# Compressed attention and block choice of a two-layer trunk: three stages put into one, four heads at a time made sixteen

### Which function is being tuned?

```python
def compress(t, pe, w1, w2):
    blocks = t[:, :, cidx] + pe.astype(f32)
    blocks = blocks.reshape(Bn, C_KV_HEADS, n_cmp, CMP_LEN * HEAD_DIM)
    return jax.nn.silu(blocks @ w1.astype(f32)) @ w2.astype(f32)

k_cmp = rms_norm(compress(kc, cmp_pe[0], cmp_w1[0], cmp_w2[0]), k_gain[0])
v_cmp = compress(vc, cmp_pe[1], cmp_w1[1], cmp_w2[1])
dist_c = (pos[:, None] - cidx[:, -1][None, :]).astype(f32)
s_c = (jnp.einsum('bgjtd,bgnd->bgjtn', q, k_cmp) * scale - slopes[None, :, :, None, None] * dist_c)
s_c = jnp.where(dist_c >= 0, s_c, -jnp.inf)
m_c = jnp.max(s_c, axis=-1, keepdims=True)
e_c = jnp.exp(s_c - jnp.where(jnp.isfinite(m_c), m_c, 0.0))
l_c = jnp.sum(e_c, axis=-1, keepdims=True)
p_c = e_c / jnp.where(l_c > 0, l_c, 1.0)
o_cmp = jnp.einsum('bgjtn,bgnd->bgjtd', p_c, v_cmp)
importance = jnp.einsum('bgjtn,nm->bgtm', p_c, overlap)
score = jnp.where(blk[None, :] > cur, -jnp.inf, jnp.where(forced, jnp.inf, importance))
top_s, top_i = lax.top_k(score, n_top)
```

### What was edited?

The three stages become one, `compress_select_stage`, and it comes before the stages that make the masks of the attention. Keys, values and first weights are laid on 128 partitions: the upper 64 rows hold the same tokens 16 later, so that one matmul does two of the 32 steps. Keys and values are therefore read twice. The position encoding goes in as two further columns of the windows. Keys and values of the compression are put twice into block-diagonal tiles `kcp` and `vcp`, so that one matmul does a pair of heads. All 16 heads of a tile of 128 queries are one unit, 8 in all, and the order of work among the engines stays: scores two ahead, values one behind. The distance bias with its mask is made on GpSimd, tile by tile, and added on VectorE. The exponential is written over the scores. Loads of keys, of values and of queries have semaphores of their own. The choice is transposed at the end of the same stage, for the upper half of the tokens.

The diff is cut to its core: the parts of the new stage follow one another as loads, GpSimd, TensorE, ScalarE, VectorE. What is left out there, the norm of the keys and the setting up of `force`, does what it did before.

```diff
-def compress_stage(nc, kvT, pe, w1, w2, k_gain, gate_cols, kcT, vc, gates, ident):
...
-def select_stage(nc, qT, kcT, vc, gates, sel, mixed, ident):
...
-def transposed_selection_stage(nc, sel, selT, ident):
...
+def compress_select_stage(nc, kvT, pe, w1, w2, k_gain, gate_cols, qT, gates, selT, mixed, ident, slopes):
+    G, J = KV_HEADS, GROUP
+    HALF = CMP_LEN // 2
+    COLS = G * SEQ
+    NW = G * CMP_PAD
+    PAIRS = C_HEADS // 2
+    FIRST = TOPN * SLC // P
...
+        t_in = st.sb("t_in", [P, 2, COLS + 2 * HALF])
+        w1s = st.sb("w1s", [P, 2, HALF, CMP_HIDDEN])
...
+        kcp = st.sb("kcp", [P, G, P])
+        vcp = st.sb("vcp", [P, G, P])
+        q = st.sb("q", [P, PAIRS, SEQ])
...
+        s, pn = (st.sb(x, [P, 2, C_HEADS, CMP_PAD]) for x in ("s", "pn"))
+        pt = st.sb("pt", [P, 2, PAIRS, P])
...
+        ps_s = st.ps("ps_s", [P, 2, 2 * BANK])
+        ps_t = st.ps("ps_t", [P, 2, BANK])
+        ps_o = st.ps("ps_o", [P, 2, BANK])
...
+            for v, done in ((0, k_in), (1, v_in)):
+                kv = kvT[v * G:(v + 1) * G, 0:HD, :].rearrange("g r t -> r g t")
+                to = t_in[:, v, 0:COLS].rearrange("p (g t) -> p g t", g=G)
+                wv = w1[v, :, :].rearrange("(e l d) h -> e d l h", e=2, d=HD)
+                for half in range(2):
+                    rows = slice(half * HD, half * HD + HD)
+                    sp.dma_start(w1s[rows, v, :, :], wv[half]).then_inc(done, 16)
+                    sp.dma_start(to[rows, :, 0:SEQ - half * HALF], kv[:, :, half * HALF:SEQ]).then_inc(done, 16)
...
+            for n in range(2):
+                tok = slice(n * BANK, (n + 1) * BANK)
+                for half in range(2):
+                    of = qT[:, 0:HD, tok].rearrange("(j e) r t -> e r j t", e=2)[half]
+                    sp.dma_start(q[half * HD:half * HD + HD, :, tok], of).then_inc(q_in[n], 16)
...
+            def make_bias(i):
+                if i >= 2:
+                    pool.wait_ge(biased, i - 1)
+                nc.gpsimd.iota(dist_i[:, i % 2, :], pattern=[[-CMP_STRIDE, CMP_PAD]], base=i * P - (CMP_LEN - 1),
+                               channel_multiplier=1).then_inc(dist_done, 1)
+                pool.wait_ge(dist_done, 2 * i + 1)
+                nc.gpsimd.tensor_copy(dist[:, i % 2, :], dist_i[:, i % 2, :]).then_inc(dist_done, 1)
+                pool.wait_ge(dist_done, 2 * i + 2)
+                nc.gpsimd.tensor_tensor(bias[:, i % 2, :, :],
+                                        dist[:, i % 2, :].rearrange("p (o n) -> p o n", o=1).to_broadcast([P, C_HEADS, CMP_PAD]),
+                                        bcast(nslope[:].rearrange("p (h o) -> p h o", o=1), CMP_PAD), ALU.mult).then_inc(bias_step, 1)
+                pool.wait_ge(bias_step, i + 1)
+                nc.gpsimd.affine_select(out=bias[:, i % 2, :, :], in_=bias[:, i % 2, :, :], compare_op=ALU.is_ge, fill=NEG,
+                                        base=i * P - (CMP_LEN - 1), pattern=[[0, C_HEADS], [-CMP_STRIDE, CMP_PAD]],
+                                        channel_multiplier=1).then_inc(bias_done, 1)
...
+            for v in range(2):
+                ins = nc.tensor.transpose(ps_t[:, 1, v * HALF:(v + 1) * HALF], pes[:, v, :, :].rearrange("l e d -> l (e d)"),
+                                          ident[0:HALF, 0:HALF])
+            ins.then_inc(peT_ready, 1)
...
+            te.wait_ge(tail_set, 2)
+            te.wait_ge(peT_done, 1)
+            for v, done in ((0, k_in), (1, v_in)):
+                te.wait_ge(done, 64)
+                for l in range(HALF):
+                    windows = t_in[:, v, l:l + CMP_STRIDE * (NW + 1) + 1:CMP_STRIDE]
+                    ins = nc.tensor.matmul(ps_s[:, 0, v * BANK:v * BANK + NW + 2], w1s[:, v, l, :], windows, start=l == 0,
+                                           stop=l == HALF - 1)
+                ins.then_inc(hid_ready, 1)
+            te.wait_ge(w2_in, 16)
+            te.wait_ge(hid_done, 1)
+            for g in range(G):
+                ins = nc.tensor.matmul(ps_o[0:CMP_PAD, 0, g * HD:(g + 1) * HD], hid_k[:, g, :], w2s[:, 0, :], start=True, stop=True)
+            ins.then_inc(c_ready, 1)
+            te.wait_ge(hid_done, 2)
+            for g in range(G):
+                ins = nc.tensor.matmul(ps_o[:, 1, g * HD:(g + 1) * HD], hid_v[:, g, :, :].rearrange("p e n -> p (e n)"), w2s[:, 1, :],
+                                       start=True, stop=True)
+            ins.then_inc(c_ready, 1)
+            te.wait_ge(ktok_done, 1)
+            for g in range(G):
+                ins = nc.tensor.transpose(ps_t[:, 0, g * CMP_PAD:(g + 1) * CMP_PAD], ktok[:, g, :, :].rearrange("p e d -> p (e d)"),
+                                          ident[0:CMP_PAD, 0:CMP_PAD])
+            ins.then_inc(ktr_ready, 1)
+            te.wait_ge(kcp_done, 2)
+            def scores(i):
+                if i % 4 == 0:
+                    te.wait_ge(q_in[i // 4], 32)
+                if i >= 2:
+                    te.wait_ge(biased, i - 1)
+                for m in range(PAIRS):
+                    ins = nc.tensor.matmul(ps_s[:, i % 2, m * P:(m + 1) * P], q[:, m, i * P:(i + 1) * P], kcp[:, m // 2, :],
+                                           start=True, stop=True)
+                ins.then_inc(s_done, 1)
+            def transposes(i):
+                te.wait_ge(pn_done, i + 1)
+                if i:
+                    te.wait_ge(pt_done, i)
+                rows = pn[:, i % 2, :, :].rearrange("p (m e) n -> p m (e n)", e=2)
+                for m in range(PAIRS):
+                    ins = nc.tensor.transpose(ps_t[:, m // 4, (m % 4) * P:(m % 4 + 1) * P], rows[:, m, :], ident[:])
+                ins.then_inc(t_done, 1)
+            def values(i):
+                te.wait_ge(pt_done, i + 1)
+                if i == 0:
+                    te.wait_ge(vcp_done, 2)
+                else:
+                    te.wait_ge(o_taken, i)
+                for m in range(PAIRS):
+                    ins = nc.tensor.matmul(ps_o[:, m // 4, (m % 4) * P:(m % 4 + 1) * P], pt[:, i % 2, m, :], vcp[:, m // 2, :],
+                                           start=True, stop=True)
+                ins.then_inc(o_done, 1)
+            scores(0)
+            scores(1)
+            for i in range(TT):
+                transposes(i)
+                if i:
+                    values(i - 1)
+                if i + 2 < TT:
+                    scores(i + 2)
+            values(TT - 1)
...
+            te.wait_ge(biased, TT)
+            te.wait_ge(sel_done, TT - FIRST)
+            for i in range(FIRST, TT):
+                ins = nc.tensor.transpose(ps_s[0:G * N_SLC, 0, (i - FIRST) * P:(i - FIRST + 1) * P],
+                                          sel[:, i - FIRST, :, :].rearrange("p g n -> p (g n)"), ident[:])
+            ins.then_inc(selT_ready, 1)
...
+            act.wait_ge(peT_ready, 1)
+            nc.scalar.activation(t_in[:, :, COLS:COLS + HALF], ps_t[:, 1, 0:2 * HALF].rearrange("p (v l) -> p v l", v=2), ACT.Copy)\
+                .then_inc(peT_done, 1)
+            for v in range(2):
+                act.wait_ge(hid_ready, v + 1)
+                nc.scalar.activation(pb[:, v:v + 1], ps_s[:, 0, v * BANK + NW:v * BANK + NW + 1], ACT.Copy).then_inc(pb_done, 1)
+                act.wait_ge(pb_done, v + 1)
+                of = ps_s[:, 0, v * BANK:v * BANK + NW]
+                if v == 0:
...
+            def exps(i):
+                act.wait_ge(top1_done, i + 1)
+                for h in range(C_HEADS):
+                    ins = nc.scalar.activation(s[:, i % 2, h, :], s[:, i % 2, h, :], ACT.Exp, bias=top1[:, i % 2, h:h + 1],
+                                               accum_out=rowsum[:, i % 2, h:h + 1])
+                ins.then_inc(e_done, 1)
+            def take(i):
+                act.wait_ge(t_done, i + 1)
+                if i >= 2:
+                    act.wait_ge(o_done, i - 1)
+                nc.scalar.activation(pt[:, i % 2, :, :], ps_t[:].rearrange("p b (m c) -> p (b m) c", c=P), ACT.Copy).then_inc(pt_done, 1)
+            for i in range(TT + 1):
+                if i < TT:
+                    exps(i)
+                if i:
+                    take(i - 1)
...
+            def maxima(i):
+                dve.wait_ge(s_done, i + 1)
+                dve.wait_ge(bias_done, i + 1)
+                if i >= 2:
+                    dve.wait_ge(pn_done, i - 1)
+                nc.vector.tensor_tensor(s[:, i % 2, :, :], ps_s[:, i % 2, :].rearrange("p (h n) -> p h n", n=CMP_PAD),
+                                        bias[:, i % 2, :, :], ALU.add).then_inc(biased, 1)
+                dve.wait_ge(biased, i + 1)
+                nc.vector.tensor_reduce(top1[:, i % 2, :], s[:, i % 2, :, :], AX.X, ALU.max, negate=True).then_inc(top1_done, 1)
+            def normalize(i):
+                at = 2 * i
+                dve.wait_ge(e_done, i + 1)
+                nc.vector.reciprocal(rl[:, i % 2, :], rowsum[:, i % 2, :]).then_inc(link, 1)
```

(172 more changed lines are left out.)

246 lines of the change are left out of this document (22 added, 224 removed).

### What did one profiled run look like?

One profiled execution on the slowest core, in us unless ns is written; L12 is line 12 of the kernel. 1 busy time (PEld: TensorE's weight loads), 2 busy tenths in 40 slices (PEclk: granted clock), 3 DMA queues, 4 the chain that ended last, 5 costly groups with the idle time before them and its releaser, 6 DMA issues. The chain is left out here.

```text
span 4011.1 us, 46382 instructions
## 1 busy us (share of the span) xinstructions
PE 3463.5 (86%) x17061; PEld 2898.9 (72%) x17061; DVE 1654.7 (41%) x3187; ACT 1222.4 (30%) x2492; POOL 118.3 (3%) x152
## 2 busy tenths in 40 slices
PE   5997673776889999997996877699999879999998
PEld 4886563665778888886886666588788668888887
DVE  3133784445223232324430044588788332323323
ACT  3233332333122121223331132466566222221211
POOL 0000000000000000000000000111111000000000
PEclk8998786888999999998995555899999989999999
DMA  3344001332022121212733000321120111212112
GB/s 116 100 106 113 16 6 40 68 64 67 6 63 74 58 70 57 74 45 62 175 91 66 22 22 0 65 62 32 33 63 1 42 48 53 74 53 79 63 59 84
DMA packets 262495, 239.79 MB, mean 60 GB/s; under 512 B 41928, under 2 KB 203720, under 8 KB 262280
## 3 DMA queue, kind: packets, MB, share of 16 engines
q1 hardware_dynamic: 262200, 236.67, 22.1%
q0 software_dynamic: 80, 0.26, 0.1%
HBM read 191.58 MB, written 45.29 MB: 59 GB/s over the span
## 5 line engine op out<-in xcount | busy, mean ns | idle before, releaser
L498 PE MATMUL ffn_acc<-ffn_hT_hi,ffn_w_hi 128*128 128x512 f32 x1408 | 435.9, 391 | 17.5 <-DVE ffn_w_lo L579 17.5
L498 PE MATMUL ffn_acc<-ffn_hT_lo,ffn_w_hi 128*128 128x512 f32 x1408 | 435.3, 390 | 0.0
L498 PE MATMUL ffn_acc<-ffn_hT_hi,ffn_w_lo 128*128 128x512 f32 x1408 | 434.8, 390 | 0.0
L579 DVE TENSOR_TENSOR ffn_w_lo<-ffn_raw,ffn_w_hi 128x1024 fp32r<-128x1024 f32 x88 | 107.9, 1226 | 738.5 <-ACT ffn_w_hi L538 738.5
L1153 PE MATMUL in_acc<-in_w_hi,hT_hi 128*128 128x512 f32 (+1 forms) x832 | 330.4, 397 | 14.8 <-DVE in_w_lo L1233 14.8
L1637 ACT ACTIVATE at_pr<-at_ps_s 128x512 f32<-128x512 f32 x480 | 224.2, 467 | 335.2 <-PE at_ps_s L1570 332.8
L1155 PE MATMUL in_acc<-in_w_hi,hT_lo 128*128 128x512 f32 (+1 forms) x832 | 325.6, 391 | 0.0
L1154 PE MATMUL in_acc<-in_w_lo,hT_hi 128*128 128x512 f32 (+1 forms) x832 | 324.9, 391 | 0.0
L538 ACT ACTIVATE ffn_w_hi<-ffn_raw 128x1024 fp32r<-128x1024 f32 x88 | 93.3, 1060 | 750.1 <-PE ffn_acc L498 737.2
L1696 DVE TENSOR_TENSOR at_p_lo<-at_pr,at_p_hi 128x512 fp32r<-128x512 f32 x480 | 273.0, 586 | 110.2 <-ACT at_p_hi L1644 109.7
L498 PEld LDWEIGHTS ffn_acc<-ffn_hT_hi,ffn_w_hi 128*128 128x128 f32 x1408 | 265.4, 189 | 73.1 <-DVE ffn_w_lo L579 18.1
(11 more groups left out here) (307 smaller groups left out, 6090.8 us busy)
## 6 DMA issues: line engine op xcount, KB each, us to landing
ffn_d_raw<-in_ffn_w_down SPq DMA_DIRECT2D x176, 256.0 KB, 2.8
ffn_raw<-in_ffn_w_gate SPq DMA_DIRECT2D x44, 512.0 KB
ffn_raw<-in_ffn_w_up SPq DMA_DIRECT2D x44, 512.0 KB
in_raw<-in_hy_w_in SPq DMA_DIRECT2D x56, 256.0 KB
proj<-in_nat SPq DMA_DIRECT2D x40, 256.0 KB, 2.1
in_raw<-in_nsa_w_in SPq DMA_DIRECT2D x40, 256.0 KB
sel_q<-q1T SPq DMA_DIRECT2D x16, 264.0 KB
at_qa<-q1T_hi SPq DMA_DIRECT2D x16, 264.0 KB
```

What stands on the lines that cost most here:

```text
L498: ins = nc.tensor.matmul(acc[:, m, half, :], w[:, m, k, :], h[:, k, half * HALF:(half + 1) * HALF], start=k == 0 and w is w_hi and h is hT ...
```

### What were the times without the change?

| | |
|---|---|
| time, median of 3 (lowest to highest) | 4008.18 us (4007.93 to 4010.99) |
| the profiled execution: time, span | 4013.12 us, 4011.1 us |
| busy: PE, PEld, DVE, ACT, POOL | 86%, 72%, 41%, 30%, 3% of the span |
| mean granted TensorE clock | 0.897 |
| DMA | 239.79 MB, mean 60 GB/s |

### What did the forecast say?

The prediction took the stage to be bound by latency, no single engine setting the time. Gains of 55 to 60 us before the first score and 110 in the loop, together 165 to 175, gave 3838 us, range 3810 to 3870.

### Faster or slower?

Change in run time: -4.7%.

The kernel takes 3820.47 us (median of 4 runs, 3818.27 to 3824.24) instead of 4009.59: the ratio is 0.9527, with a 95% interval of 0.951 to 0.9543. That is 189 us less. The profiled execution of the kernel after has a span of 3818.7 us.

The account below looks back on a forecast made before the run.

Parts of the forecast that it names:

- the mechanism: Compression and selection stage: bound by latency, no single engine setting the time; removed, halved and grouped work shortens it, 165 to 175 us.
- Pairs: Loop: a window record of 252 columns cost 0.43 us, so one of 128 should cost 0.22; 16 per tile, 3.4 us.
- The loop with its end: From first score to stage end: 108 us plus 7 for the transposed choice and its store, 115 instead of 225.7.
- The terms that the prediction names: Loop, per tile: scores 3.4 us, values as much, transposes about 2, two vector passes of 1.23 each, normalising 1.75; sum given 13.5.
- its 108 us: Loop: 8 tiles at 13.5 us each, said to come to 108 us with fill and drain.
- Normalising: Loop, vector work after the exponentials: 1.75 us per tile of 16 heads.
- The choice: Loop: estimated at 5 us, hidden under transposes and values.
- The first score: Start of the stage: first score 60 to 66 us in instead of 121.0, a gain of 55 to 60 us.
- the price of the doubled loads: Before the first score: doubled input loads cost time, partly paid for by early query loads and an early key product.
- Window matmuls of about 27 us: Compression before the first score: using 128 rows halves the window matmuls from 54.7 to about 27 us.
- The way to slower: Loop: GpSimd's bias over 35 us a tile makes the loop above 285 us, kernel about 4020; chance of slower 0.015.

### Why was the prediction right, and where its terms were off?

The prediction was 3838 us, in a range of 3810 to 3870, and the kernel takes 3820.5. The direction, the place and the mechanism were right; the gain came out as 189 us where 165 to 175 were summed: 124.1 instead of 110 in the loop (from the first score to the end of the stage), 65.2 instead of 55 to 60 ahead of it.

**The main cause.** The stage was a serial chain through VectorE and TensorE, and the change shortens TensorE's links. One turn for 16 heads fell from 26.8 us (four units of 6.7) to 11.1 (the full turns took 10.3 to 12.3), of which TensorE's transposes, values and scores gave 13.5 and VectorE's passes 2.3. Two runs that each undo a part of the change divide the loop's 124.1 us into three pieces. With one head per score and value matmul the loop took 168.6 us, at a granted clock of 0.50. With pairs, but only 64 rows at work and so again 0.50, it took 119.2. As changed, with a clock of 0.75, it takes 101.6. So 57.1 us lie between the old loop (225.7, at 0.52) and the one with 16 heads a unit and single heads per score and value matmul; 49.4 us are the pairs in those matmuls; 17.6 us are the clock, but for some 2 us by estimate that come with the 64 rows. Undoing the pairs alone loses the last two pieces, 67.0 us, since the clock fell with them. The first piece holds all that was not undone, and is read from the traces alone: about 6.1 us a tile, 49 us in all (transposes of two heads at once 2.1, normalising 1.4, scores 1.0, values 0.8, bias and maximum 0.8), and some 6 us at the end of the stage, where the turning of the choice takes 5.3 to 5.7 us instead of 11.8. With 16 units of 8 heads the loop took 122.4 us, 20.8 more than with 8 of 16, at a clock of 0.67.

**Pairs: right in size.** The prediction scaled a record of 252 columns, 0.43 us, down to 0.22 us for one of 128. At clock 0.50 sixteen such records took 3.6 us, 0.22 each. The scaling ends there: a record of 64 columns took 0.21 to 0.22 us as well. That is why two heads in one record cost what one did.

**The clock: the missing term.** The sum took TensorE's lower level for granted, 3.4 us each for scores and values. In the changed loop the granted clock has a mean of 0.75, scores took 1.98 us and values 2.3 to 3.4. Within that loop 16 records took 3.4 us at 0.50 and 1.9 at 1.00. With matmuls over 64 rows, which put the clock back to 0.50, the turn was 14.25 us where 13.5 were predicted. The loop with its end was put at 115 us and took 101.6; with the clock at 0.50 it took 119.2. The terms that the prediction names add up to 13.0 us a tile, not 13.5, and its 108 us are eight times 13.5, with nothing left for fill and drain.

**Normalising: too small where GpSimd works beside it.** It was put at 1.75 us a tile and took 2.71 in four tiles, since a copy of 16 elements per partition took 1.12 us beside GpSimd's bias work; in one turn it ended at 2248.51 us, just when GpSimd's multiply did (2248.49). In the last three tiles, where GpSimd has nothing to do, normalising took 1.76. With the bias work gone from the loop the copy took 0.17 us and the loop 98.0 us, 3.6 less. The Trainium skill's page "SBUF — State Buffer", section "Who interferes with whom", says that VectorE copies can take a port pair which they share with GpSimd and that the second to ask waits; the trace agrees, with 1.12 us against 0.17.

**The choice: hidden, as said.** It was put at 5 us, under transposes and values. It took 4.35 us (2273.39 to 2277.74), and the next scores started at 2277.55 without waiting for it.

**The first score: 55.1 us into the stage, where 60 to 66 were estimated.** The four parts were the right ones: position matmuls gone (27.5 us), windows halved (from 54.5 to 29.3), loads of the keys alone (from 24.7 to 18.3), queries already there (of 13.6 us to the first score 7.6 are left). With the 64 rows restored in the windows alone the first score came at 81.7 us and the kernel took 3848 us. The error was in the price of the doubled loads, which the early start was to pay for only in part. The keys' loads landed after 18.3 us. The values' landed after 33.3, later than all loads together before (24.7), but behind the matmuls of the keys: TensorE waited only 0.86 us for them.

**"Window matmuls of about 27 us" was right by chance of two things that cancel.** The clock there was 0.86 to 0.88, not 0.50, yet the 64 records took 28.4 us. The matmuls read every 16th element; with neighbouring elements instead the phase of the values fell from 14.15 to 9.64 us. Here the step is 64 bytes, and at a granted clock of 1.00 a record took 0.43 us with the step and about 0.2 without. The Trainium skill's page "Advanced Engine Details and Errata", section "SBUF Cachelines", says that reads which go to another 16-byte line each time pay a penalty. The trace agrees at the full clock, with 0.43 us against about 0.2; at 0.50 records with the step took the same 0.43 to 0.44.

**The way to slower did not come near.** It needed a GpSimd bias of over 35 us a tile; the four steps took 0.18, 0.24, 1.90 and 1.15 to 2.15 us.

### What carries over to other kernels?

In a serial chain over several engines, add up the turn link by link, from start to start, and shorten the link that is bound by count: a TensorE record of 64 columns cost as much as one of 128 here (0.21 to 0.22 us at clock 0.50), so filling the columns with a second head through a block-diagonal operand was worth 49 of 124 us, and 67 with the clock that came with it. Price TensorE at both of its levels when the shape of its work changes; here that was up to 17.6 us, more than the 13.4 by which the forecast of the loop missed. And look at what an idle engine is given to do: GpSimd's bias never limited the loop by its own length, but it stretched a tiny VectorE copy on the chain from 0.17 to 1.12 us.

### What did the runs show of the hardware that was not expected?

- The granted clock differed between matmuls of different shape. With window matmuls over 64 rows TensorE was busy without pause for 55.8 us at 0.50, its 1.2 GHz level. With 128 rows and the same 258 columns two phases of 14.2 us each had 0.86 and 0.88, and within them the full level. In the loop, 128 rows and 128 columns had 0.75; 64 rows and 128 columns 0.50; 128 rows and 64 columns 0.50, though TensorE was then busy for 125.5 of 168.6 us, more than the 55.5 of 101.6 at 0.75. Why the clock differs, these runs do not settle.
- Window matmuls that read every 16th float took 0.43 to 0.44 us per record at either level; at the full level neighbouring floats halved that.
- A 16-element VectorE copy took 1.12 us instead of 0.17 beside a GpSimd multiply. GpSimd's mask step, which followed, took 1.15 us where it ran alone and 2.15 where it overlapped VectorE's normalising product over 1,024 columns.
